# Half-row score products, wide masks, GpSimd square sums and a reordered opening in a hybrid attention and pooling layer

**Trace summary.** One profiled execution on the slowest core, in us unless ns is written; L12 is line 12 of the kernel. 1 busy time (PEld: TensorE's weight loads), 2 busy tenths in 40 slices (PEclk: granted clock), 3 DMA queues, 4 the chain that ended last, 5 costly groups with the idle time before them and its releaser, 6 DMA issues.

```text
span 323.8 us, 5374 instructions; the slowest of 8 cores (319.6 to 323.8 us)
## 1 busy us (share of the span) xinstructions
PE 296.7 (92%) x1945; PEld 260.8 (81%) x1945; DVE 232.3 (72%) x445; ACT 164.6 (51%) x367; POOL 55.2 (17%) x42
## 2 busy tenths in 40 slices
PE   0279999989998899999999989899999999999994
PEld 0158888769987687888888969899999999999992
DVE  0579697687736989997797612779998886575664
ACT  4353457631456865946657540555354445344350
POOL 2000000000001910000000000099947540000001
PEclk9999999999999999999999997999999999999999
DMA  6999998995485807446599997999999999999001
GB/s 185 302 340 328 342 325 271 296 339 184 184 242 211 253 9 260 134 168 222 153 345 295 328 352 259 317 316 342 347 336 328 288 327 349 352 328 326 4 0 66
DMA packets 23929, 83.78 MB, mean 259 GB/s; under 512 B 2656, under 2 KB 3680, under 8 KB 23904
## 3 DMA queue, kind: packets, MB, share of 16 engines
q1 hardware_dynamic: 23904, 83.46, 78.3%
HBM read 82.92 MB, written 0.52 MB: 258 GB/s over the span
## 4 chain that ended last, share of the span: by engine, by line
PE 69%; DMA 15%; DVE 9%; issue 3%; SPq 2%; ACT 1%; DVEq 0%; ACTq 0%
PE ps L1108 25%; PE ps L1092 16%; DMA ring<-w 15%; PE ps L1344 9%; PE ps L1117 4%; DVE ring L742 4%; PE ps L1118 4%; PE ps L1119 4%; PE ps L1186 3%; PE ps L1354 1%; DVE later_lo L852 1%; SPq L401 1%; PE ps L1175 1%; DVE wv_lo L764 1%; PE ps L1314 1%
## 5 line engine op out<-in xcount | busy, mean ns | idle before, releaser
L1108 PEld LDWEIGHTS ps<-h,ring 128*128 128x128 f32 x672 | 78.2, 190 | 1.7
L1108 PE MATMUL ps<-h,ring 128*128 128x130 f32 x672 | 78.4, 274 | 0.0
L742 DVE SCALAR_TENSOR_TENSOR ring<-ring,c_row 128x1024 f32<-128x1024 f32 x38 | 46.2, 1247 | 10.4 <-DMA ring<-w 10.4
L1117 PE MATMUL ps<-wk_hi,x_hi 128*128 128x512 f32 x64 | 27.3, 427 | 14.4 <-DVE wk_lo L758 13.9
L1054 DVE TENSOR_TENSOR wd_lo<-ring,wd_hi 128x1024 fp32r<-128x1024 f32 x22 | 33.6, 1529 | 4.2 <-ACT wd_hi L718 4.2
L461 POOL TENSOR_TENSOR ring<-ring,c_act 128x1024 f32<-128x1024 f32 x8 | 19.2, 2402 | 96.0 <-DVE h L1012 96.0
L701 ACT ACTIVATE cgate<-ps,params 128x128 f32<-128x128 f32 x22 | 10.1, 457 | 37.3 <-PE ps L1108 34.7
L1117 PEld LDWEIGHTS ps<-wk_hi,x_hi 128*128 128x128 f32 x64 | 12.7, 199 | 19.1 <-DVE wk_lo L758 15.1
L1032 DVE SCALAR_TENSOR_TENSOR cgate<-ps,params,cgate 128x128 f32<-128x128 f32 x44 | 15.3, 348 | 17.4 <-ACT cgate L701 16.6
L1117 PE MATMUL ps<-wv_hi,x_hi 128*128 128x512 f32 x64 | 25.7, 402 | 1.6 <-DVE wv_lo L764 1.6
L1118 PE MATMUL ps<-wk_lo,x_hi 128*128 128x512 f32 x64 | 26.2, 410 | 0.0
(11 more groups left out here) (155 smaller groups left out, 588.2 us busy)
## 6 DMA issues: line engine op xcount, KB each, us to landing
ring<-w SPq DMA_DIRECT2D x124, 512.0 KB, 11.4
x_raw<-xb SPq DMA_DIRECT2D x7, 512.0 KB, 8.5
ring<-xr SPq DMA_DIRECT2D x5, 512.0 KB, 7.3
w_key<-w SPq DMA_DIRECT2D x4, 512.0 KB, 15.4
w_value<-w SPq DMA_DIRECT2D x4, 512.0 KB, 14.9
w_u<-w SPq DMA_DIRECT2D x4, 512.0 KB, 6.6
rows<-xr SPq DMA_DIRECT2D x3, 512.0 KB, 8.6
rows<-w SPq DMA_DIRECT2D x2, 512.0 KB, 8.4
```

What stands on the lines that cost most here:

```text
L742: v_.scalar_tensor_tensor(out=src, in0=src, scalar=1.0, in1=c_row[:, :], op0=ALU.mult, op1=ALU.mult, accum_out=mod_sum[:, n:n + 1]).then_i ...
L1108: mm = t_.matmul(dst, raw(chunk, k), moving(k), start=(k == 0), stop=(k == KT - 1))
L1117: t_.matmul(dst, hi, w_hi[:, k, :], start=(k == 0), stop=False)
```

**Starting point.**

- time, median of 3: 328.06 us (325.0 to 330.13)
- profiled execution, its own time: 325.73 us
- span of the slowest core (1): 323.8 us (others from 319.6)
- granted TensorE clock, by core: 0.995 to 1.0
- PE, DVE, ACT, POOL busy: 92%, 72%, 51%, 17%
- chain that ended last: PE 69%, DMA 15%, DVE 9%, issue 3%
- HBM read: 82.92 MB, 258 GB/s over the span
- scores start (first, last block): 89.8 us, 178.6 us
- FFN starts, ends: 207 us, 320 us

**Computes.**

```python
h = modulate(rmsnorm(x, norm1_g), shift1, scale1)       # shift, scale, gate: silu(c) @ ada_w + ada_b
u, q, k, v = split(h @ w_in)                            # 512 columns each, 8 heads of 64
y_pool = pool_mixer(u, pool_w, pool_b, pool_scale)
qh, kh = rmsnorm(q, q_norm_g), rmsnorm(k, k_norm_g)     # per head
# stick-breaking attention, strictly causal (s < t)
z = qh @ kh.T / sqrt(64)
log_1m = where(causal, log_sigmoid(-z), 0)
later = cumsum(log_1m, reverse=True) - log_1m
a = exp(where(causal, log_sigmoid(z) + later, -inf))
o = rmsnorm(a @ v, attn_out_g)
x = x + gate1 * (concat(y_pool, o) @ w_out)
h2 = modulate(rmsnorm(x, norm2_g), shift2, scale2)
gate, val = split(causal_conv3(h2 @ w_up))              # 2 * 2816 columns
x = x + gate2 * ((silu(gate) * val) @ w_down)
```

**Modification.** Eight edits made together:

- Scores: queries are kept as they are, without padding, and each head's product takes its own 64 rows of keys and queries. Heads are ordered so that row halves and accumulation banks alternate; TensorE waits for all three units of the block before ahead of the first score, and heads stand in another order in the buffers (`HEAD_AT`).
- Masks of blocks 0 and 1: one product for each unit, over a mask repeated for three heads.
- The squares of the core's own columns: GpSimd adds the eight tiles in three steps, one product with ones is left of eight, and it stands after the keys of step 3.
- Parameters needed first come with the rows of c; the rest comes after chunk `ada` 5.
- Products of zeros (20, 5, 5) stand ahead of the first three key products.
- Row tiles 0 to 3 land in two slots laid over the key buffers, earlier in the stream; their norms stand among the high halves of the value weights on ScalarE.
- Low halves of the value weights run one step further ahead, two `ada` sums run ahead of block 0, and blocks 1 and 4 have one fewer each.
- The weights of block 0 stand ahead of the key squares on ScalarE; outputs and turned keys of block 5 stand ahead of the pool maps on TensorE. At the end VectorE adds the residual of quarter 1 ahead of gating quarters 2 and 3.

```diff
+HEAD_AT = (0, 2, 4, 1, 3, 5, 6, 7)
+SCORE_ORDER = (0, 7, 2, 1, 4, 3, 6, 5)
...
+WARM = (20, 5, 5)
+
+SUMS_BEFORE = 2
+SUMS_IN = tuple(tuple(range(a, b)) for a, b in ((18, 21), (21, 24), (24, 28), (28, 32), (32, 35), (35, 38), (38, 40), (40, 40)))
...
-         ("ada", 4), ("wk", 2), ("ada", 5), ("ada", 6), ("wk", 3), ("ada", 7), ("wv", 0), ("ada", 8), ("wv", 1), ("ada", 9),
-         ("wv", 2), ("ada", 10), ("wv", 3), ("xr", 0), ("ada", 11), ("xr", 1), ("ada", 12), ("xr", 2), ("xr", 3), ("ada", 13),
-         ("xr", 4), ("ada", 14), ("ada", 15)]
+         ("ada", 4), ("wk", 2), ("ada", 5), ("ada", 6), ("wk", 3), ("ada", 7), ("wv", 0), ("ada", 8), ("xr", 0), ("wv", 1),
+         ("ada", 9), ("xr", 1), ("wv", 2), ("ada", 10), ("xr", 2), ("wv", 3), ("ada", 11), ("xr", 3), ("ada", 12), ("xr", 4),
+         ("ada", 13), ("ada", 14), ("ada", 15)]
     s += [("q", j) for j in range(KT // 2)] + [("u", g) for g in range(GROUPS)]
-    s += [("ada", n) for n in SUMS_IN[0]] + [("x", 5), ("x", 6), ("ada", 19), ("ada", 20), ("xr", 5), ("xr", 6), ("x", 7)]
-    s += [("ada", 21), ("ada", 22), ("xr", 7)]
+    s += [("ada", n) for n in range(16, 21)] + [("x", 5), ("x", 6), ("ada", 21), ("ada", 22), ("xr", 5), ("xr", 6), ("x", 7)]
+    s += [("ada", 23), ("xr", 7)]
     s += [("ada", n) for n in range(SUMS_IN[2][0], 5 * KT)] + [("out", m) for m in range(KT)]
     for f in range(FT):
         s += [("gate", f), ("val", f), ("down", f)]
...
+KEY_SLOT = {("xr", 0): 0, ("xr", 1): 1, ("xr", 2): 0, ("xr", 3): 1}
...
-        mask_b = [new(f"mask_b{b}", [P, Q], BF16) for b in range(2)]
-        c_act, c_row = new("c_act", [P, KT]), new("c_row", [P, D])
+        mask_b = [new(f"mask_b{b}", [P, 3 * Q], BF16) for b in range(2)]
+        c_act, c_in = new("c_act", [P, KT]), new("c_row", [P, D + HEAD_END])
+        c_row, head_sb = c_in[:, 0:D], c_in[:, D:]
...
-        q_pad = new("q_pad", [P, HEADS, Q])
+        q_cols = new("q_cols", [P, PAIRS, Q])
...
+        ring += [at(f"first_rows{j}", [P, CH], F32, k_at + HALF * 4 + 4 * CH * j) for j in range(2)]
...
         def _(sp):
-            sp.dma_start(c_row[:, :], cb).then_inc(s_cb, 16)
-            sp.dma_start(par_sb[:, :], par).then_inc(s_par, 16)
+            sp.dma_start(c_in[:, :], cb).then_inc(s_cb, 16)
             n_w = 0
             for chunk in STREAM:
                 if chunk[0] == "x":
...
                 sp.dma_start(ring[j][:, :], src).then_inc(s_ring[j], 16)
                 if chunk == ("ada", 1):
                     sp.dma_start(x_own[:, :, :], xo).then_inc(s_xo, 16)
+                if chunk == ("ada", 5):
+                    sp.dma_start(par_sb[:, :], par).then_inc(s_par, 16)
                 if chunk == ("ada", 7):
                     sp.dma_start(first_sb[:, :], first).then_inc(s_first, 16)
                 if chunk == ("ada", 11):
...
             g_ = nc.gpsimd
             g_.memset(zeros_b[:, :], 0.0).then_inc(s_fill, 1)
             g_.memset(ones[:, :], 1.0).then_inc(s_fill, 1)
-            g_.memset(q_pad[:, :, :], 0.0).then_inc(s_fill, 1)
+
+            def own_square_sums():
+                pool.wait_ge(s_sq, 1)
+                for n in (4, 2):
+                    g_.tensor_tensor(sq[:, 0:n, :], sq[:, 0:n, :], sq[:, n:2 * n, :], ALU.add).then_inc(s_sqpart, 1)
+                    pool.wait_ge(s_sqpart, 1 if n == 4 else 2)
+                g_.tensor_tensor(sq[:, 0, :], sq[:, 0, :], sq[:, 1, :], ALU.add).then_inc(s_sqsum, 1)
 
             steps = [0]
 
...
+            own_square_sums()
...
             wk_high(7)
-            for k in range(KT):
-                wv_high(k)
+            for k in range(4):
+                row_rstd(k)
+                wv_high(2 * k)
+                wv_high(2 * k + 1)
             for b in KEYS_FIRST[:4]:
                 key_raw(b)
+            row_rstd(4)
             for k in range(KT):
-                if k < EARLY:
-                    row_rstd(k)
                 own_tile(k)
             for b in range(VALUES_FIRST):
                 value_raw(b)
...
                     value_raw(4)
                 if b + 1 < NB:
                     key_cols(b + 1)
+                if b == 0:
+                    weights(b)
                 if b < 6:
                     key_squares(b + 2)
                     key_rstd(b + 2)
-                weights(b)
-                if b == 0:
+                if b:
+                    weights(b)
+                else:
                     pooled_input(1, O0 + 1, 3, 4)
                 if b + 1 < NB:
                     later_high(b)
...
+                if k == 0:
+                    dve.wait_ge(s_par, 16)
                 v_.tensor_scalar(modc[:, n:n + 1], mod_sum[:, n:n + 1], c_("ada_b", n, n + 1), None,
...
-            def padded_queries():
+            def normed_queries():
                 dve.wait_ge(s_qrstd, 3)
                 dve.wait_ge(s_setup, 1)
-                dve.wait_ge(s_fill, 3)
                 for bank, n, m in ((Z0, 3, 0), (Z0 + 1, 1, 3)):
-                    for par in range(2):
-                        rows = slice(HD * par, HD * par + HD)
-                        v_.scalar_tensor_tensor(out=q_pad[rows, 2 * m + par:2 * (m + n):2, :],
-                                                in0=ps[rows, bank, 0:n * Q].rearrange("p (m t) -> p m t", t=Q),
-                                                scalar=qk_gain[rows, :],
-                                                in1=qsq[rows, Q * m:Q * (m + n)].rearrange("p (m t) -> p m t", t=Q),
-                                                op0=ALU.mult, op1=ALU.mult).then_inc(s_qpad, 1)
+                    v_.scalar_tensor_tensor(out=q_cols[:, m:m + n, :],
+                                            in0=ps[:, bank, 0:n * Q].rearrange("p (m t) -> p m t", t=Q), scalar=qk_gain[:, :],
+                                            in1=qsq[:, Q * m:Q * (m + n)].rearrange("p (m t) -> p m t", t=Q), op0=ALU.mult,
+                                            op1=ALU.mult).then_inc(s_qpad, 1)
...
             ada_sum(KT)
             shift_of(0)
             wk_low(KT - 1)
-            wv_low(0)
+            for k in range(3):
+                wv_low(k)
             dve.wait_ge(s_rstd, 1)
             v_.tensor_tensor(h_own[:, :, :], x_own[:, :, :], bc(rstd_own[:, :], [P, KT, OWN], 1),
                              ALU.mult).then_inc(s_ownnorm, 1)
-            wv_low(1)
             shift_product("wk", 0)
             for k in range(1, KT):
                 ada_sum(KT + k)
                 shift_of(k)
-                if k + 1 < KT:
-                    wv_low(k + 1)
+                if k + 2 < KT:
+                    wv_low(k + 2)
                 shift_product("wk", k)
                 if k == 4:
                     dve.wait_ge(s_fill, 2)
...
                 if k == 5:
                     dve.wait_ge(s_tab2, 16)
                     for b in range(2):
-                        v_.tensor_copy(mask_b[b][:, :], tab2_sb[:, TAB2_COL[f"mask{b}"]]).then_inc(s_setup, 1)
+                        v_.tensor_copy(mask_b[b][:, :].rearrange("p (h t) -> p h t", t=Q),
+                                       bc(tab2_sb[:, TAB2_COL[f"mask{b}"]], [P, 3, Q], 1)).then_inc(s_setup, 1)
             for k in range(3):
                 shift_product("wv", k)
             key_rows(0)
...
             key_sums(1)
             key_rows(3)
             key_norm(1)
+            ada_sum(16)
             for b in range(VALUES_FIRST):
                 value_rows(b)
-            padded_queries()
+            normed_queries()
             key_rows(4)
             value_rows(3)
+            ada_sum(17)
             x_low(5)
...
             def own_mean_squares():
                 pe.wait_ge(s_fill, 2)
-                pe.wait_ge(s_sq, 1)
-                for k in range(KT):
-                    mm = t_.matmul(ps[:, KTB, 0:OWN], ones[:, :], sq[:, k, :], start=(k == 0), stop=(k == KT - 1))
-                mm.then_inc(s_ms, 1)
+                pe.wait_ge(s_sqsum, 1)
+                t_.matmul(ps[:, KTB, 0:OWN], ones[:, :], sq[:, 0, :], start=True, stop=True).then_inc(s_ms, 1)
...
             def scores(b):
                 pe.wait_ge(s_kT, b + 1)
-                for g, (h0, h1) in enumerate(UNIT_HEADS):
-                    if b:
-                        pe.wait_ge(s_attn, NU * (b - 1) + g + 1)
-                    for h in range(h0, h1):
-                        z = ps[:, Z0 + g, Q * (h - h0):Q * (h - h0) + Q]
-                        keys_of = kT[b % 2][:, P * (h // 2):P * (h // 2) + P]
-                        mm = t_.matmul(z, keys_of, q_pad[:, h, :], start=(h == h0), stop=True, skip_group_check=True)
-                        if b < 2:
-                            mm = add(z, ident_b[:, :], mask_b[b][:, :])
-                    mm.then_inc(s_z, 1)
+                if b:
+                    pe.wait_ge(s_attn, NU * b)
+                for n, h in enumerate(SCORE_ORDER):
+                    c = HEAD_AT.index(h)
+                    g = c // 3
```

(76 more changed lines are left out.)

**Predicted.** Weight stream and VectorE sums bound the kernel to about 70 us, TensorE from 75 to 190 us and in the FFN. Opening 4.0 plus attention 6.0 minus 0.5 for waiting on weights gives 9.5 us: 328.1 to 318.6 us, range 313.5 to 324.0.

**Outcome.** The kernel now needs 2.7% more time.

The kernel after the change takes 335.68 us (335.66 to 335.74, 4 runs) against 327.91 us (325.0 to 330.13, 4 runs) before: ratio 1.0268, 95% interval 1.0202 to 1.0334. It is slower, where 318.6 us was forecast. The span of the slowest core grew from 323.8 to 333.4 us. Two runs further down took 340.04 and 352.68 us while the cores of a die ran at a lower clock than usual; such slow runs count in the medians and ranges given, but not in the ratios.

The account below looks back on a forecast made before the run.

Parts of the forecast that it names:

- The step that failed: Opening, 50 to 55 us: with tiles in the key buffers the stream's idle quarter closes, about 1.5 us.
- some 6 us ahead at 66 us: Opening: zero products, column sums moved to GpSimd and a removed 1.65 us wait could put TensorE some 6 us ahead.
- a cold array in the opening only: Opening, 20 to 25 us: TensorE retires 14 products against 24 at 50 to 55 us, because the array starts cold.
- The opening's 4 us: Up to the shift row: about 1.5 us from the stream's gap, the rest from clock and order of sums; 4 us.
- named as the limit: End of the opening: the shift row needs the last shift sum, and so the stream; not all 6 us kept.
- Block 1 was said to give nothing back: Attention, block 1: no gain, as exponents wait 1.35 us for VectorE's loss and key squares come behind the weights.
- 0.85 us a block: Attention scores: alternating row halves should bring 1.95 us a block near 1.11 us, sparing 0.85 us.
- not 6: Attention: blocks 0 and 2 to 7 give about 6 us from half-row scores and wide masks.
- The strongest way to no gain: Half-row products don't overlap, 0.11 us each, and the opening stays with the stream: 324.5 us; within 2% had chance 0.24.

**Why the prediction was wrong.**

The prediction said 318.6 us, 9.5 us faster; the kernel took 335.68 us against 327.91, ratio 1.0268. The main cause is the part that lands the row tiles of x in two slots over the key buffers, earlier in the stream. With that part taken out of the change and the rest kept, the kernel took 323.79 us, ratio 0.9936; with that part alone added to the kernel before, 336.12 us, ratio 1.0336. The two differences, 3.3% and 3.4%, agree.

- The step that failed: that the tiles' part would only close a gap of the weight stream between 50 and 55 us and give about 1.5 us. The gap did close (DMA share 0.75 before, 0.96 after in those 5 us), but closing it brought nothing forward: the last modulation sum that the shift row needs started at 66.70 us, 66.45 before. Meanwhile the part built a new chain. The copies of the raw keys free the banks that the values need; they now write where the tiles lie, and stand behind four tiles squared and the last value weights on ScalarE. Two slots for four tiles let the third be issued only at 41.5 us, and the fourth is squared at 55.9 us. TensorE waited 10.3 us ahead of the values. With tiles 2 and 3 back in the weight ring and the stream in its new order the wait was 5.4 us and the time 330.63 us, so about half of the wait is the reuse of the slots. In that run the wait ended behind the last value weights, which land at 52.1 us behind three more tiles and were converted from 46.8 us on before; that the new order of the stream makes all of this half is argued from these rows. The prediction asked what the slots relieve (the ring) and not what they hold back.
- It called TensorE some 6 us ahead at 66 us. It was hardly ahead: by the median of the eight cores the first keys were done at 48.4 us, and at 49.3 us before. Products ran at their short step of 0.23 us sooner, but TensorE then waited 2.0 to 3.7 us, by core, for low halves of x that VectorE makes from what the stream brings, where before it waited 0.5 to 1.0 us. Even the small lead turned into a longer wait (10.3 us against 8.9 us with the tiles' part alone), since the end of the wait is set by the tiles.
- After each of the two long waits TensorE is cold, that is at half clock. The first value products took 0.43 us each from start to start until about 64 us and 0.23 after, with a granted clock of 0.50 between 58 and 60 us, which is the 1.2 GHz level. The Trainium skill, "TensorE: Matmul & The Clock Gate", Part 1, says that an idle array is clocked at half rate and that activity releases it; the trace agrees. The prediction counted a cold array in the opening only and had no term for what a new wait costs behind it.
- The opening's 4 us: the zero products did warm the array (behind the first key product the next ones followed at 0.24 us, where before it was 0.43), yet with the tiles back in the ring the shift row started at 70.38 us on the slowest core, against 70.34 before, and at 68.86 and 68.89 us in two further kernels with the same opening. By the median core it was 67.7 to 67.9 us in the three, against 68.4 before. So the term was about 0.6 us instead of 4, and 1.5 us at most. The wait of 1.65 us for the last low half of the value weights did go, but on five of eight cores the shift row then waited 0.3 to 1.3 us for the last shift sum: the sums that end this stage still wait for the stream, which was named as the limit and then not priced.
- Block 1 was said to give nothing back. It took more. The weights of block 0 now stand ahead of the key squares on ScalarE. TensorE so reaches the exponents of block 1 sooner, 18.8 us behind the first score of block 0 instead of 21.6, and VectorE, which needs those squares ahead of the losses of block 1, has the losses later, at 23.7 us instead of 22.9. The wait grew from 1.35 to 4.9 us, the clock fell to half, and the exponents took 5.57 us instead of 2.96. Without the tiles' part, putting the key squares first again took the time from 323.79 us (0.9936) to 318.59 us (0.9804), with TensorE there at 20.2 us, the losses at 21.8, a wait of 1.64 us and exponents of 2.97 us. This is the second loss, 1.3% of the time. With three more steps of fill in that hole instead, the wait was 2.9 us, most cores still went cold, and the ratio was 0.9867, with an interval (0.9798 to 0.9935) that overlaps the one around 0.9936.
- The half-row scores were priced at 0.85 us a block; they measured 0.70 us (1.79 to 1.09), so the mechanism holds. The Trainium skill, "TensorE: Matmul & The Clock Gate", Part 3, says that products on different row groups of the array run at the same time; the trace agrees, with 1.09 us for eight heads instead of 1.79. But alone in the kernel before, scores and masks gave 0.67% (ratio 0.9933), about 2.2 us on the slowest core and 3.2 us on the median core, and not 6. Waits for the weights and losses of 1.8 and 1.6 us, instead of 1.0 and 1.35, took back part in block 1; from block 1 to block 2 the step stayed 13.5 us, since VectorE sets it; blocks 3, 4 and 5 gave 0.70 us each; and ahead of the pool maps TensorE waited 0.9 us for value rows, so that the step to block 6 was 0.44 us longer.
- The strongest way to no gain that it named was that half-row products don't overlap. It was the wrong one: nothing in the sum asked what the tiles in the key buffers would hold up. The 318.59 us of the kernel without the tiles' part and with the key squares first lies on the forecast by luck: its opening gave about 0.6 us instead of 4.

What is left open: how much the square sums on GpSimd cost. Between 23 and 28 us a modulation sum on VectorE took 1.88 us instead of 1.23 while GpSimd was adding, and TensorE then waited 2.0 us for a low half of x; no run took this part out alone. Nor did a run try the zero products alone, or the new order of the stream alone.

**What to carry to other kernels.**

Before a buffer is laid over another, follow who writes the lower tenant next, and in which queue of which engine that write stands: here a copy that frees an accumulation bank stood behind loads that had nothing to do with it. An engine that is made faster ahead of an arrival that does not move only waits longer, and here TensorE then also started cold; so look for the last arrival of a stage before adding up savings. When two steps in the queue of one engine change places, follow both: one consumer comes sooner and the other later, and the wait between them grows by the sum. When several edits are made together, price each as if it were alone and look for the one that can lose more than all others gain.

**What the runs showed of the hardware.**

A short wait and a long one differ by more than their length. In block 1 the twelve exponent products took 2.97 us after a wait of 1.64 us, 4.60 us after 2.89 us and 5.57 us after 4.92 us; after 2.89 us it depended on the core, and six of eight went to a granted clock between 0.50 and 0.78. VectorE's work on two tensors slows while GpSimd works: in the kernel before, three low halves of the running sums took 2.80 us beside the pooling and 1.38 us without it, and a modulation sum 2.16 us instead of 1.22. The Trainium skill, "GPSIMD Engine Reference", section 8, Key points, has GpSimd share its memory interfaces with VectorE, with contention where VectorE has two inputs there; the traces agree. In the kernel after, sums and low halves between 113.7 and 123 us take some 3 us more than alone (2.16 and 1.91 instead of 1.22, 2.53 instead of 1.38), just ahead of the losses for which TensorE waits 4.9 us there. The kernel before has the same slowing ahead of these losses, so it does not explain the difference between the two. That the hole would be shorter by as much without the pooling is argued from these rows and was not tried.
